# Extra TensorE products of the constant table, at eight places of a four-stage encoder kernel

### Which function is being tuned?

```python
h = rms_norm(x, g0) * (1 + sc_a) + sh_a          # adaLN, mod = silu(c) @ ada_w + ada_b
proj = h @ w_in                                  # latents of attention, r k v w a g of RWKV-7
o_attn = mla_attend(...)                         # 8 heads, past of 2,048 keys for the sample
S, y = wkv_scan(S0, r, decay, k, v, kk, a)       # delta-rule state, token by token
o_rw = (head_group_norm(y) + bonus) * g
x = x + gt_a * rms_norm(concat(o_attn, o_rw) @ w_out, g1)
h = rms_norm(x, g2) * (1 + sc_f) + sh_f
x = x + gt_f * rms_norm((silu(h @ w_gate) * (h @ w_up)) @ w_down, g3)
```

### What was edited?

A helper `busy` issues `count` float32 products, 128 x 128 weights (the identity) against 384 columns of the constant table, into a PSUM bank that nobody reads at that time. They signal nothing and wait for nothing. 37 of them are added, at eight places; nothing is removed.

```diff
+def busy(nc, m, bank, count):
+
+    for _ in range(count):
+        nc.tensor.matmul(m.ps[:, bank, 0:3 * P], m.con[:, K_IDENT:K_IDENT + P], m.con[:, 0:3 * P], start=True, stop=True)
...
 # projection
+        busy(nc, m, 3, 4)
         pe.wait_ge(root_ready, 3)
         for n, c in FIRST_PRODUCTS:
+            if (n, c) == (0, 1):
+                busy(nc, m, 5, 4)
             pe.wait_ge(w_lo, SPLIT_NO[n])
             product(n, c)
...
                 for piece in PREP_SLOTS.get((n, c), []):
                     small(piece)
+                if n >= TILES - 2:
+                    busy(nc, m, 1, 1)
                 product(n, c) if chunks_of(n) > 1 else own_product(n)
+        busy(nc, m, 1, 3)
         for piece in TAIL:
             small(piece)
...
 # recurrence
+        busy(nc, m, 1, 4)
         for i in range(2):
             g_product(i)
...
         for n, i in enumerate(L_ORDER):
+            if n == 13:
+                busy(nc, m, 1, 4)
             if n >= 2:
                 pe.wait_ge(ev["l"], n - 1)
             l_product(i, 5 + 2 * (n % 2))
...
 # attention, behind the products L1712 over y_own
         mm.then_inc(y_mm, 1)
+        busy(nc, m, 6, 8)
         pe.wait_ge(m.att_in, 16 * (4 + KKV + 1))
...
 # feed_forward, behind the output projection
+        busy(nc, m, 5, 4)
         sums(0)
         sums(1)
+        busy(nc, m, 5, 4)
```

### What did one profiled run look like?

The page is one execution under the profiler, slowest core; times in us unless marked ns, Lnnn a source line. Parts: engine busy times, 40 slices in busy tenths (PEclk is TensorE's granted clock), DMA queues, the critical chain, the costliest instruction groups (busy, mean ns, idle before and its releaser), DMA issues. The chain is left out here.

```text
span 727.9 us, 17316 instructions; the slowest of 8 cores (714.2 to 727.9 us)
## 1 busy us (share of the span) xinstructions
PE 626.6 (86%) x7619; PEld 545.7 (75%) x7619; DVE 324.0 (45%) x638; ACT 203.2 (28%) x432; POOL 90.9 (12%) x66
## 2 busy tenths in 40 slices
PE   2846999999999966578989899699998959999995
PEld 1406989898898865577777788555756959999995
DVE  0629548173975572656456243185366150000003
ACT  2405454364444512221122121142244120000001
POOL 0003442233213000130111100030000000000000
PEclk9956999999999997799999799789999969999999
DMA  8990212512527358356866553645000899987201
GB/s 219 325 330 7 61 54 65 118 33 64 124 66 168 109 173 248 53 117 194 194 141 208 162 159 86 196 148 237 2 1 1 251 328 355 309 297 268 101 1 31
DMA packets 91174, 109.28 MB, mean 150 GB/s; under 512 B 58230, under 2 KB 65622, under 8 KB 89596
## 3 DMA queue, kind: packets, MB, share of 16 engines
q1 hardware_dynamic: 86684, 107.66, 49.7%
q10 hardware_dynamic: 4416, 0.52, 0.5%
HBM read 97.72 MB, written 10.44 MB: 149 GB/s over the span
## 5 line engine op out<-in xcount | busy, mean ns | idle before, releaser
L949 PE MATMUL ps<-hhi,whi 128*128 128x364 f32 (+1 forms) x288 | 99.1, 344 | 7.8 <-DVE hlo L731 7.8
L949 PE MATMUL ps<-hlo,whi 128*128 128x364 f32 (+1 forms) x288 | 96.4, 335 | 0.0
L949 PE MATMUL ps<-hhi,wlo 128*128 128x364 f32 (+1 forms) x288 | 96.2, 334 | 0.0
L2029 PE MATMUL ps<-h,ff_ring 128*128 128x136 f32 x704 | 87.1, 283 | 3.8 <-DVEq L1994 3.8
L2029 PEld LDWEIGHTS ps<-h,ff_ring 128*128 128x128 f32 x704 | 85.1, 194 | 4.1 <-issue 4.1
L949 PEld LDWEIGHTS ps<-hhi,whi 128*128 128x128 f32 x288 | 55.6, 193 | 13.2 <-issue 12.8
L2000 DVE TENSOR_TENSOR act<-ps,sil 128x136 f32<-128x136 f32 x22 | 6.6, 300 | 113.4 <-PE ps L2029 113.4
L949 PEld LDWEIGHTS ps<-hlo,whi 128*128 128x128 f32 x288 | 55.6, 193 | 0.2
L949 PEld LDWEIGHTS ps<-hhi,wlo 128*128 128x128 f32 x288 | 55.6, 193 | 0.0
L465 POOL TENSOR_TENSOR wlo<-wraw,whi 128x1024 fp32r<-128x1024 f32 x12 | 38.2, 3180 | 133.5 <-ACT whi L524 133.5
L2037 PE MATMUL ps<-act,ff_ring 128*128 128x136 f32 x352 | 44.2, 279 | 0.0
(11 more groups left out here) (307 smaller groups left out, 1129.4 us busy)
## 6 DMA issues: line engine op xcount, KB each, us to landing
late_slab<-in_ada_w SPq DMA_DIRECT2D x64, 256.0 KB, 4.7
ff_ring<-in_w_gate SPq DMA_DIRECT2D x22, 512.0 KB, 5.8
ff_ring<-in_w_up SPq DMA_DIRECT2D x22, 512.0 KB, 6.7
ff_ring<-in_w_down SPq DMA_DIRECT2D x22, 512.0 KB, 8.1
wraw<-in_w_tiles SPq DMA_DIRECT2D x20, 512.0 KB, 4.3
slab<-in_ada_w SPq DMA_DIRECT2D x8, 1024.0 KB, 22.1
ops<-scan SPq DMA_DIRECT2D x17, 384.0 KB, 9.5
w_out<-in_w_out SPq DMA_DIRECT2D x8, 512.0 KB, 11.9
```

What stands on the lines that cost most here:

```text
L949: mm = nc.tensor.matmul(ps[:, 3 * u + c, 0:w], wt[n % W_RING][:, k, :], x[:, k, a:a + w], start=(k == 0 and i == 0), stop=(k == KD - 1 and ...
L2029: mm = nc.tensor.matmul(ps[:, 4 + 2 * x + f % 2, 0:OWN], w[:, P * k:P * k + P], h2[:, k, :], start=(k == 0), stop=(k == KD - 1))
```

### How long did it take before?

| | |
|---|---|
| runs | 734.54 and 758.3 us |
| profiled execution, time | 729.72 us |
| its span, slowest core (6) | 727.9 us |
| spans of the eight cores | 714.2 to 727.9 us |
| mean granted clock of TensorE, core 6 | 0.930 |
| PE busy | 626.6 us (86%) |
| DVE busy | 324.0 us (45%) |
| ACT busy | 203.2 us (28%) |

### What happened to the run time?

New time over old: 1.011, so slower.

| | before | after |
|---|---|---|
| median of the runs, us | 731.32 (10 runs) | 742.24 (11 runs) |
| profiled execution, us | 729.72 | 745.23 |
| span of the slowest core | 727.9 | 743.4 |
| PE busy, us | 626.6 | 643.0 |

The ratio of after to before is 1.011, 95% interval 1.0072 to 1.0149: slower by some 8 us. In some executions the cores of one die run at a lower clock and the time is some per cent longer (the 758.3 us among the two runs ahead of the prediction is one), so every ratio here compares the other runs alone, in which the kernel before took 729 to 735 us.

What follows compares the result with a forecast made beforehand. TensorE was taken to bound most of the kernel (busy 86% of the span). Terms -3 + 0.5 - 2 + 5 + 2.3 = +3 us on an undisturbed 732 to 735 us; with earlier runs' spread, 738 us, range 724 to 756 us.

Steps and rivals of the forecast that it cites:

- Price of one added product: All added products: each estimated at 0.7 us at full clock and 1.4 us at half, from the norm products' 0.72 us.
- Projection, -3 us: Projection's start: four products fit a 6.1 us wait; full clock returns 3 of some 6 us lost to low clock.
- End of projection, +0.5 us: End of the projection stage: the few products added there are about even, +0.5 us.
- Scan, four products behind the barrier absorbed (0), and -2 us won by four more in the wait that follows: Scan's start: some 4 us behind the barrier absorbed by a 5.9 us wait; four more there keep clock up, -2 us.
- Attention, +7 us of delay less 2 us won by the clock: +5 us: Attention's start: eight products behind the barrier delay the query products about 7 us; higher clock gives perhaps 2 back.
- Channel mixer, +2.3 us: Channel mixer: four products ahead of the norm's sums +2.6 us; four before the first gate product -0.3 us.
- The strongest way to the other side: Whole kernel: clock holds through every stage start, DMA waits hide barriers' products, some 14 us back; faster by over 2% 0.12.

### Why was the prediction wrong?

The main cause of the slowdown is the 12 products that stand behind the barrier between two stages, above all the 8 at the start of attention. With the 12 alone the kernel took 1.0096 times the time before, nearly the 1.011 of the full change; with the other 25 alone 1.0033; and with 12 products ahead of the two barriers and nothing else 0.996. With attention's 8 alone it took 1.0029 (0.9983 to 1.0075), too wide an interval to tell them from nothing, but in the trace they put the first query product off by 6.5 us, of which 3.1 came back by the first output product.

The forecast was 738 us with +3 us as the sum. Measured was 742.24 us, inside its range, but the loss was about 8 us, over twice the sum. And 738 us lay below the 746.42 us that the two first runs gave as median, so the figure read as a small gain although the sum said a small loss. Two terms failed above all: the 3 us that the clock was to win in projection, and the 2 us that it was to win in the scan. Neither was there. Point by point, for the full change, in differences of the medians over the eight cores where nothing else is said:

- **Price of one added product, 0.7 us at full and 1.4 us at half clock.** Fair: four took 2.74 us at a clock of 1.00 (0.69 each), and four took 4.47 us at 0.62 in the mean (1.12 each). 37 were busy 32.9 us.
- **Projection, -3 us.** This step failed. The clock did rise, from 0.50 to 1.00 in the window from 60 to 64 us on the slowest cores, but the stage took 184.9 us from its first to its last product instead of 183.4, and 184.0 with only its first eight added products: no shorter, within the 1.6 us by which such a stretch differs from run to run. VectorE, busy all the time there, paces the first products: the second group of them began 8.7 us behind the first, before and after. The prediction said that VectorE feeds them and still took half of the clock's worth. What TensorE did faster, it waited later: 3.3 us for the rows of its next small product on the slowest core, where the slowest core before had waited 1.3, with the clock at 0.50 in the window behind it; such dips showed on four cores instead of two.
- **End of projection, +0.5 us.** Nothing can be seen of it: from the stage's last product to its last norm product for the bonus it took 29.2 us instead of 29.5, core by core.
- **Scan, four products behind the barrier absorbed (0), and -2 us won by four more in the wait that follows.** The absorbing held for the most part, the gain failed. The first scan product came 5.7 us later relative to the end of projection (13.0 instead of 7.3 us). The trace of the kernel before shows what can take that up (core 6, all engines; start us, duration us, engine, line):

```profile
280.60 0.32 SPq L1108 DMA_DIRECT2D ld<-diag  x1
...
284.77 0.42 DVE L1254 TENSOR_TENSOR gkt<-ps,con 128x256 f32<-128x256 f32 x1 [2.48 <-PE ps L1331]
...
291.32 0.18 DVE L248 COPY xd<-ld 128x8 f32<-128x8 f32 x1 [5.68 <-DMA ld<-diag]
...
297.40 0.69 DVE L261 TENSOR_REDUCE xd<-prod 128x64 f32<-128x512 f32 x1
...
298.12 0.38 DVE L265 COPY xt<-xd 128x256 f32<-128x256 f32 x1
298.52 0.36 ACTq L1113 DMA_DIRECT2D diag<-xd  x1
299.20 0.34 ACTq L1114 DMA_DIRECT2D diag<-xt  x1
299.58 0.65 ACT L1217 COPY lt<-ps 128x256 f32<-128x256 f32 x2 [6.24 <-issue]
300.00 2.64 PEld L1331 LDWEIGHTS ps<-ops 64*64 64x64 f32 x48 [6.07 <-ACT lt L1217]
```

  VectorE masks the first two products of the stage, then inverts the first blocks; ScalarE's queue issues the stores of the inverse, and only behind these comes the eviction for which TensorE waits. The masks are what the added products put off. But the inversion did not begin behind them: VectorE waited 5.7 us more for a load (1.4 to 5.7 us on the eight cores), and that load is issued when the engines have met, whatever TensorE does. With the barrier's 12 products alone this wait shrank to nothing on four cores and to 1.3 us at most on the others; the first scan product came 4.8 us later, GpSimd's first block only 0.5 us (31.8 instead of 31.1 us behind projection's last norm product for the bonus, with the difference taken on each core first). In the full change 3.2 of 5.7 us came back, +2.5 us (33.3 instead of 31.1 us core by core); there the load landed 9.8 us behind its issue in the median instead of 8.3, and whether the change did that is open. Of the gain of 2 us nothing was seen: with the four products in the wait and none behind the barrier, first scan product to first block took 23.9 us instead of 24.0. TensorE's wait ends with VectorE's chain, so a full clock ahead of it moves nothing.
- **Attention, +7 us of delay less 2 us won by the clock: +5 us.** The delay was right in kind, the clock's part was not, although the size fits. By the prediction's own prices eight products, half of them at the low clock, are 8.4 us and not 7. Measured, the query products came 6.3 us later and 2.8 us came back, so +3.5 us. More than half of what came back is seen at the first pair of heads, which took 2.00 us to the next instead of 3.60. VectorE has other work at the start of the stage; before, this stood ahead of its evictions for the first query products, and with the queries put off it was done by then (core 5, before and after):

```profile
460.33 2.11 PE L1720 MATMUL ps<-cq,wq 128*128 128x136 f32 x12
461.50 1.29 DVE L1633 COPY kt<-krope 32x1024 f32<-32x1024 f32 x2
463.92 1.93 PE L1720 MATMUL ps<-cq,wq 128*128 128x136 f32 x12 [1.49 <-DVE q_all L1640]
...
464.32 1.29 DVE L1648 COPY kt<-krope 32x1024 f32<-32x1024 f32 x2
469.75 1.55 PE L1736 MATMUL ps<-cq,wq 128*128 128x136 f32 x12
471.75 1.93 PE L1736 MATMUL ps<-cq,wq 128*128 128x136 f32 x12 [0.45 <-ACT q_all L1582]
```

  It is not the clock: with the added products ahead of the barrier the clock was 1.00 there on seven cores, nothing was put off, and the first pair took 3.56 us. From the second pair on a pair starts 2.15 us after the last, as it did before on seven of the eight cores, where the clock stood at 1.00 by then; only on core 0, at 0.50, had it been 2.92 us. What gave back the rest is open.
- **Channel mixer, +2.3 us.** Too high: +2.5 us for the four products ahead of the norm's sums was right, but those before the first gate product won 2.2 us rather than 0.3. With them alone they ended 0.5 us before VectorE's release, and the products behind them are TensorE's own, so the full clock counted there in full.
- **The strongest way to the other side: 720 us, with full clock at every stage start and the barriers' products hidden by DMA waits.** In the scan such a wait did hide most of them; in attention VectorE's other work hid a part. Part of the gain was to be had ahead of the barrier: there the window from 280 to 284 us stood at 1.00 on all eight cores, and the whole was worth 0.4%.

What held of the reasoning: idle time before a barrier's release cannot be filled by what stands behind the barrier. The wait of 5.2 us before the scan's first product became one of 5.7 us before an added product.

The Trainium skill, TensorE: Matmul & The Clock Gate, Part 1, says of the clock that "the default state is throttled, and activity releases the throttle". This case's traces agree: identity products whose result nobody reads took the clock from 0.50 to 1.00. The Trainium skill, Perfetto Trace Analysis, section Identifying the Most-Contended Engine, holds that the busy share of products is no good measure of how close a kernel is to its limit. Here PE busy rose from 626.6 to 643.0 us while the kernel became slower; the share of weight loads, one of the two measures that the section prefers, went from 75% to 74% of the span.

### What carries over to other kernels?

Before filling a wait, look at what ends it: work behind a barrier did not fill the barrier's own wait, work ahead of it did (+1.0% against -0.4% here for 12 products). Work behind a barrier costs less where the next stage waits for another engine or a load anyway: in the scan at most 2.5 of 5.7 us stayed, in attention 3.5 of 6.3. A higher clock is worth its time only where TensorE itself paces what follows: the gate products gave all of their 2.2 us, the first products of projection none. And place the filler by the order of the trace, between the instruction before the gap and the one after it: four products stood one sum too early and cost their full 2.5 us.

### What did the runs show of the hardware?

On the slowest core a gap of 3.3 us in front of one small product was followed by a window at 1.2 GHz, where on the slowest core before a gap of 1.3 us in the same place left the clock at 2.4 GHz (two other cores, with gaps of 2.0 and 2.8 us there, dipped before too): a faster engine that has to wait longer can lose its clock by it. The gap alone does not decide: a core with a gap of 1.6 us dipped to 0.69 in the full change, and with only the first eight added products two cores with gaps of 2.1 and 2.2 us stayed at 1.00.

All eight cores held a granted clock of 1.00 from 110 to 210 us in the kernel before, with PE busy 98.7 of 100 us on each.

The long stretch of the scan, from GpSimd's first block to attention's first product, is the noisiest of the kernel: 157.3 to 163.2 us on single cores before, 153.0 to 162.2 and 158.1 to 166.9 us in two variants without an edit in the scan, 155.4 to 174.2 us in the full change. Nothing in these runs explains it, and the spread is larger than every effect looked for here.
